# MLP stage of a decoder block: scaled rows of all pairs but the first transposed by DMA instead of TensorE

**Profiler page.** The page is one execution under the profiler, slowest core; times in us unless marked ns, Lnnn a source line. Parts: engine busy times, 40 slices in busy tenths (PEclk is TensorE's granted clock), DMA queues, the critical chain, the costliest instruction groups (busy, mean ns, idle before and its releaser), DMA issues.

```text
span 2152.8 us, 50805 instructions; the slowest of 8 cores (2135.9 to 2152.8 us)
## 1 busy us (share of the span) xinstructions
PE 2088.8 (97%) x17539; PEld 1474.6 (68%) x17712; DVE 830.4 (39%) x1575; ACT 759.4 (35%) x1868; POOL 708.7 (33%) x1168
## 2 busy tenths in 40 slices
PE   6999999999999799999999999999999999999998
PEld 3556676777767677877787766666666666666665
DVE  4876777777676333333333411111111111111110
ACT  4545555555554222222222232333233332222221
POOL 4202222222221222232232344444444444444432
PEclk9999999999999999999999999999999999999999
DMA  9945555565565856767865641101111111110000
GB/s 170 193 96 125 130 137 127 134 135 127 133 134 114 157 108 156 169 128 155 171 137 133 181 165 40 40 30 40 40 40 40 40 41 40 40 40 21 21 21 21
DMA packets 224696, 213.66 MB, mean 99 GB/s; under 512 B 161344, under 2 KB 169664, under 8 KB 223424
## 3 DMA queue, kind: packets, MB, share of 16 engines
q1 hardware_dynamic: 199744, 168.97, 27.7%
q0 software_dynamic: 24128, 40.38, 13.6%
q10 hardware_dynamic: 576, 1.05, 0.2%
HBM read 158.18 MB, written 62.91 MB: 103 GB/s over the span
## 4 chain that ended last, share of the span: by engine, by line
PE 87%; DMA 4%; POOL 4%; issue 3%; ACT 1%; DVE 1%; SPq 0%; POOLq 0%; DVEq 0%; ACTq 0%
PE bank L1417 20%; PE bank L526 17%; PE bank L1400 15%; PE bank L540 11%; PE bank L534 9%; PE bank L1141 5%; POOL uT L1516 3%; DMA xb<-xprev 2%; PE bank L343 2%; PE bank L333 1%; DMA wo<-w_out 1%; PE bank L642 1%; PE bank L648 1%; PE bank L675 1%; PE bank L685 1%
## 5 line engine op out<-in xcount | busy, mean ns | idle before, releaser
L1400 PE MATMUL bank<-cxT,wup 128*128 128x256 bf16 x4096 | 457.6, 273 | 6.6 <-ACT rr L1440 6.6
L1417 PE MATMUL bank<-wdn,uT 128*128 128x512 bf16 x2000 | 439.5, 379 | 2.5
L1400 PEld LDWEIGHTS bank<-cxT,wup 128*128 128x128 bf16 x4096 | 398.1, 98 | 60.1 <-issue 11.3
L1516 POOL TENSOR_TENSOR uT<-rr 128x256 bf16<-128x256 f32 x512 | 350.1, 692 | 101.6 <-ACT rr L1440 97.5
L1417 PEld LDWEIGHTS bank<-wdn,uT 128*128 128x128 bf16 x2048 | 200.3, 98 | 238.3
L1440 ACT ACTIVATE rr<-bank 128x256 f32<-128x256 f32 x512 | 196.3, 384 | 266.9 <-PE bank L1400 196.5
L1471 DVE SCALAR_TENSOR_TENSOR ctmp<-bank,dss,gpml 128x512 f32<-128x512 f32 x64 | 45.1, 747 | 540.6 <-POOL dss L1505 540.6
L540 PE MATMUL bank<-winA,xT 128*128 128x512 bf16 (+1 forms) x1225 | 244.5, 346 | 3.3
L526 PE MATMUL bank<-xTg,wg 128*128 128x256 bf16 x2048 | 235.8, 274 | 2.5 <-ACT sgr L1176 2.3
L526 PEld LDWEIGHTS bank<-xTg,wg 128*128 128x128 bf16 x2048 | 201.1, 98 | 29.9 <-issue 2.8
L534 PE MATMUL bank<-xT,winA 128*128 128x128 bf16 x3336 | 202.4, 219 | 0.0
(11 more groups left out here) (111 smaller groups left out, 2213.5 us busy)
## 6 DMA issues: line engine op xcount, KB each, us to landing
xin<-x SPq DMA_DIRECT2D x32, 512.0 KB, 5.0
xres<-x SPq DMA_DIRECT2D x32, 512.0 KB, 5.9
out<-xres SPq DMA_DIRECT2D x32, 512.0 KB, 4.5
cx<-out SPq DMA_DIRECT2D x16, 1024.0 KB, 5.1
out<-cx SPq DMA_DIRECT2D x32, 512.0 KB, 2.6
xb<-xprev POOLq DMA_DIRECT2D x16, 512.0 KB, 17.1
xT_s<-xT SPq DMA_DIRECT2D x32, 256.0 KB, 2.1
ret_s<-ret SPq DMA_DIRECT2D x32, 256.0 KB, 2.3
```

What stands on the lines that cost most here:

```text
L1400: ins = pe.matmul(bank[n % 3][:, 0:256], lhsT=wup[:, k, ft * 128:(ft + 1) * 128], rhs=cxT[g % 2][:, k, :], start=(k == 0), stop=(k == 7))
L1417: ins = pe.matmul(bank[4 + 2 * cc + ct][:], lhsT=uT[:, ff, cc * 128:(cc + 1) * 128], rhs=wdn[:, ff, ct * 512:(ct + 1) * 512], start=(ff == ...
L1516: pool.tensor_tensor(out=uT[:, ft, :], in0=rr[n % 2][:], in1=rr[n % 2][:], op=ALU.mult).then_inc(po_u, 1)
```

**Starting point.**

| what | value |
|---|---|
| time, median | 2147.4 us |
| profiled execution, its own time | 2154.34 us |
| profiled execution, span of the slowest core | 2152.8 us |
| spans of the 8 cores | 2135.9 to 2152.8 us |
| mean granted TensorE clock | 0.994 to 0.997 |
| TensorE busy (matmuls) | 2088.8 us, 97% |
| GpSimd, ScalarE, VectorE busy | 33%, 35%, 39% |
| chain that ended last: TensorE | 87% |
| `down` matmuls (L1417) and `up` matmuls (L1400) on that chain | 20% and 15% |

**Task.**

```python
# per token row x of 1024 values, after the two mixers (retention and windowed attention)
h = rmsnorm(x, pre_mlp_norm)            # x * rsqrt(mean(x*x) + eps) * gain
u = square(relu(h @ w_up))              # 1024 -> 4096
x = x + rmsnorm(u @ w_down, post_mlp_norm)   # 4096 -> 1024
```

**Patch.** For chunks 2 to 31 the transposes on TensorE and the copies on VectorE are gone. In their place SyncE issues one DMA transpose for each chunk, from `cxs` in SBUF to its half of `cxT` in SBUF, after it has issued the load of rows three pairs ahead and before it waits for the present pair's results to store. The pair's two transposes wait for `cxs` to be written and for the buffer of `cxT` to be free (the `up` two pairs earlier), and from chunk 3 on each also waits for the transpose before it to land. `up` of a pair waits for its transposes in place of VectorE's copies, and whoever overwrites `cxs` from chunk 4 on waits for the transpose that read it. Chunks 0 and 1, turned at the end of the second stage, stay on TensorE.

```diff
@@ -284,6 +284,7 @@
     ld_wup = [sem("ld_wup%d" % i) for i in range(4)]
     ld_wdn = [sem("ld_wdn%d" % i) for i in range(8)]
     ld_cx = [sem("ld_cx%d" % i) for i in range(4)]
+    ld_cxT = [sem("ld_cxT%d" % i) for i in range(2)]
     st_out = [sem("st_out%d" % i) for i in range(4)]
     ac_css, po_cms, po_crs, ve_cxs, pe_ctr, ve_cxT = [
         sem(n) for n in ("ac_css", "po_cms", "po_crs", "ve_cxs", "pe_ctr", "ve_cxT")]
@@ -298,6 +299,11 @@
         e.wait_ge(ve_S, 4 * NT)
         e.wait_ge(po_gn, NT)
         e.wait_ge(po_sb, NT)
+
+    def wait_cxT(e, c):
+
+        g, cc = divmod(c, 2)
+        e.wait_ge(ld_cxT[g % 2], 32 * ((g + 1) // 2) - 16 + 16 * cc)
 
     def after_first_stores(e):
         for i in range(3):
@@ -1101,11 +1107,8 @@
     def pe_prep(pe, c):
 
         pe.wait_ge(ve_cxs, c + 1)
-        if c < 2:
-            pe.wait_ge(ve_btmp, 2 * (NT - 3) + 2)
-        else:
-            pe.wait_ge(ve_cxT, c)
-        pe_transposes(pe, bankh[6 + c if c < 2 else 3], cxs[c % 2], pe_ctr)
+        pe.wait_ge(ve_btmp, 2 * (NT - 3) + 2)
+        pe_transposes(pe, bankh[6 + c], cxs[c], pe_ctr)
 
     def pe_second(pe):
         def merge(g, j):
@@ -1160,7 +1163,10 @@
             if c >= 4:
                 act.wait_ge(po_cms, c - 3)
             if c >= 2:
-                act.wait_ge(pe_ctr, c - 1)
+                if c < 4:
+                    act.wait_ge(pe_ctr, c - 1)
+                else:
+                    wait_cxT(act, c - 2)
                 act.wait_ge(ve_cxs, c - 1)
             act.activation(out=cxs[c % 2][:], in_=cx[g % 4][:, cc, :], func=AF.Square,
                            accum_out=css[c % 4][:, 0:1]).then_inc(ac_css, 1)
@@ -1201,18 +1207,17 @@
 
     def dve_prep(dve, c):
         dve.wait_ge(po_crs, c + 1)
-        if c >= 2:
+        if 2 <= c < 4:
             dve.wait_ge(pe_ctr, c - 1)
+        elif c >= 4:
+            wait_cxT(dve, c - 2)
         dve.scalar_tensor_tensor(out=cxs[c % 2][:], in0=cx[c // 2 % 4][:, c % 2, :], scalar=css[c % 4][:, 2:3], in1=gpl[:],
                                  op0=ALU.mult, op1=ALU.mult).then_inc(ve_cxs, 1)
 
     def dve_prepT(dve, c):
-        g, cc = divmod(c, 2)
         dve.wait_ge(pe_ctr, c + 1)
-        if g >= 2:
-            dve.wait_ge(pe_up, 32 * (g - 1))
-        dve.tensor_copy(out=cxT[g % 2][:, :, cc * 128:(cc + 1) * 128],
-                        in_=bankh[6 + c if c < 2 else 3][:, 0:1024].rearrange("p (k t) -> p k t", k=8)).then_inc(ve_cxT, 1)
+        dve.tensor_copy(out=cxT[0][:, :, c * 128:(c + 1) * 128],
+                        in_=bankh[6 + c][:, 0:1024].rearrange("p (k t) -> p k t", k=8)).then_inc(ve_cxT, 1)
 
     def dve_second(dve):
         after_first(dve)
@@ -1389,7 +1394,10 @@
         pe.wait_ge(ve_t2, 4 * NG)
 
         def up(g, f0, f1):
-            pe.wait_ge(ve_cxT, 2 * g + 2)
+            if g == 0:
+                pe.wait_ge(ve_cxT, 2)
+            else:
+                wait_cxT(pe, 2 * g + 1)
             for ft in range(f0, f1):
                 n = 32 * g + ft
                 if g == 0 and ft % 8 == 0:
@@ -1419,13 +1427,7 @@
                     ins.then_inc(pe_dn, 1)
 
         for g in range(NG):
-            up(g, 0, 20)
-            if g + 1 < NG:
-                pe_prep(pe, 2 * g + 2)
-            up(g, 20, 25)
-            if g + 1 < NG:
-                pe_prep(pe, 2 * g + 3)
-            up(g, 25, 32)
+            up(g, 0, 32)
             down(g)
 
     def act_third(act):
@@ -1481,8 +1483,6 @@
             if g + 1 < NG:
                 dve_prep(dve, 2 * g + 2)
                 dve_prep(dve, 2 * g + 3)
-                dve_prepT(dve, 2 * g + 2)
-                dve_prepT(dve, 2 * g + 3)
             if g == 0:
 
                 dve.wait_ge(ve_x1, 2 * NT)
@@ -1521,6 +1521,17 @@
             inv_root_out(2 * g + 1)
 
     def sp_third(sp):
+        def rows(c):
+
+            g, cc = divmod(c, 2)
+            sp.wait_ge(ve_cxs, c + 1)
+            if g >= 2:
+                sp.wait_ge(pe_up, 32 * (g - 1))
+            if c >= 3:
+                wait_cxT(sp, c - 1)
+            sp.dma_start_transpose(out=cxT[g % 2][:, :, cc * 128:(cc + 1) * 128], in_=cxs[c % 2][:]
+                                   ).then_inc(ld_cxT[g % 2], 16)
+
 
         for i in range(2):
             sp.wait_ge(st_x1[i], 16 * (NT // 2))
@@ -1530,6 +1541,9 @@
                 if g >= 1:
                     sp.wait_ge(st_out[(g + 3) % 4], 32 * ((g + 3) // 4))
                 sp_pair(sp, g + 3)
+            if g + 1 < NG:
+                rows(2 * g + 2)
+                rows(2 * g + 3)
             for cc in range(2):
                 c = 2 * g + cc
                 sp.wait_ge(ve_co, 2 * c + 2)
```

**Predicted.** The prediction took TensorE to bound the kernel in the MLP: 30 blocks of transposes at 0.44 us leave its queue, 13.2 us, with copies and DMA transposes counting nothing, so 2147.4 - 13.2 = 2134 us, range 2126 to 2144 us.

**Effect.** The edit saved 0.54% of the run time.

The changed kernel takes 2136.47 us, against 2147.48 us before: a ratio of 0.9946, 95% interval 0.9934 to 0.9958, which is 9.0 to 14.2 us less. Each kernel ran five times and fell once into a slower state of the chip: the times are medians of all five runs, the ratio is of the other four.

What follows compares the result with a forecast made beforehand.

Steps and rivals of the forecast that it cites:

- VectorE's copies worth nothing: In the MLP: VectorE's 30 copies go too, but VectorE mostly waits in this stage, so removing them saves nothing.
- The DMA transposes free: In the MLP: 30 added DMA transposes, 3.1 us each, land before `up` needs them; their traffic is small, DMA queues nearly empty.
- The slack of about 40 us: Last rows scaled at 2037.7 us plus 1.6, their `up` begins about 2087; two transposes take 6 us, leaving about 40.
- The other side: In the MLP: transposes stuck in SyncE's queue or disturbing TensorE's reads cost 15 pairs 1.5 us each, 22.5 in all: 2157 us.

**Why the prediction was right.**

- **Main cause.** The MLP became 13.4 us shorter because 240 transposes left TensorE's queue, and TensorE is what the MLP waits for: its `up` waited for another engine 6.6 us in 884.4 before and 6.5 after. With only those transposes put back, unread, while the DMA transposes went on feeding `up`, the MLP took 884.3 us again (medians of the cores: 884.3 before, 870.9 after) and the kernel the time of before (ratio 1.0003, interval 0.9992 to 1.0013).
- **The size.** The forecast took 0.44 us for a block of eight transposes, from the start of the block to the start of the next, and came to 30 x 0.44 = 13.2 us. The MLP shows 13.4 us, 0.447 us a block. The records' 219 ns for one transpose would have given 240 x 0.219 = 52.6 us: a record shows the whole passage of a pipelined instruction, not what it holds the queue for. The Trainium skill ("TensorE: Matmul & The Clock Gate", Part 4: PE-mode transpose) gives about 275 ns for one transpose in a kernel's context, which would be an estimated 66 us here. Its counterpart in the trace is the record of 219 ns; a transpose in a block holds the queue for 0.055 us, and the measurement decides.
- **VectorE's copies worth nothing.** Right. Ahead of its copies and of the work after them VectorE waited 742.5 us before and 751.5 after, so the 20.7 us of copies were never what the stage waited for. With TensorE's transposes put back and the copies still out, the kernel took the time of before.
- **The DMA transposes free.** Right within 1.0 us. Without any transpose after the first pair the MLP took 869.9 us, with the DMA transposes 870.9, and that 1.0 us stands in two pairs that are longer by as much in the kernel before. They were forecast to land in 3.1 us each; on the slowest core they took 3.0 to 9.3, with a median of 4.2, longer than forecast where a load of rows was issued just ahead, and it did not matter.
- **The slack of about 40 us.** Right. The last two transposes are issued by 2025.1 us and land 3.0 us later, at 2028.1, and the `up` that needs them begins at about 2070.4 (its last matmul starts at 2098.3, an `up` takes some 28 us): 42 us. The Trainium skill ("DMA: Bandwidth & Descriptors", Rules for kernel authors) says to issue a DMA early, compute, and wait late. The trace agrees: issued this early, the transposes made `up` wait for no DMA. With the same transposes issued late in the pair, between its two stores, the MLP took 876.2 to 879.3 us, and 5 to 8 us of the 13.4 were lost.
- **The other side,** transposes stuck in SyncE's queue or disturbing TensorE so that each pair loses 1.5 us, did not come: `up` waited for no DMA, and its waits for ScalarE stayed at 6.5 us against 6.6.
- **The kernel's time,** forecast at 2134 us, came out at 2136.47: it moved by 11.0 us, less than the 13.4 us of the MLP. The slowest core decides it; in the profiled executions the cores reached the MLP 17 us apart before and 11 after, and the slowest core after lost 1.7 us of the MLP to a dip of its granted clock. How much of the difference each of these makes is not shown. The interval of the ratio, 9.0 to 14.2 us, holds both numbers.

**What to carry to other kernels.**

On the engine that bounds a stage, price a block of pipelined instructions by the distance from its start to the start of the next block: the records of single instructions would have put this change at four times its worth. Work moved from that engine to the DMA queues was free here because its inputs were ready some 40 us before its result was wanted, and it was issued then. Check the waits of everyone that reuses its source buffer too: with the transfer issued late, most of the loss came through ScalarE, which waited to overwrite that buffer, and little through TensorE's own wait for the result. Measure such a change by the length of its own stage on every core: after the change six of eight cores agreed on it within 0.2 us and the other two showed a dip of the clock, while the kernel's time scattered by some 3 us from run to run.

**What the runs showed of the hardware.**

A DMA transpose of a 128x1024 bf16 chunk from SBUF to SBUF landed in 3.0 to 3.1 us for the last pair, with no load issued ahead of it. Over all pairs the median was 3.3 to 4.2 us, by core, but it mixes two kinds. The first transpose of a pair took 8.0 to 10.1 us in the first pair of transposes, where two 1024 KB loads are issued just ahead of it, 5.5 to 8.0 us where one load is issued some 0.6 us ahead, and 3.0 to 3.3 us in the last two pairs, which have none. The second, issued when the first has landed, took 3.0 to 5.1 us. Issued late in the pair, away from that load, the medians were 3.3 to 3.4 us and the longest 5.2 to 5.5. That the load is what stretches them was not tried by itself.

Two of eight cores lost 1.7 us of the MLP to the clock at its start. On core 4 (columns: stretch, its length, busy time of the engines, granted clock, share of the DMA engines, GB/s):

```profile
1237.00:1245.00 8.00, 5.83 (x51) 4.54 (x48) 2.77 (x2) 2.73 (x9) 6.81 (x10) 1.00 1.00 350
1245.00:1250.00 5.00, 4.89 (x30) 3.79 (x31) 0.00 (x0) 1.82 (x5) 3.08 (x6) 0.66 0.97 385
1250.00:1255.00 5.00, 5.00 (x48) 4.48 (x47) 0.00 (x0) 2.06 (x7) 3.46 (x6) 1.00 0.46 136
```

The granted clock is 0.66 of full as a mean of the 5 us after a stretch in which TensorE was idle for about 2 us of 8, so part of it ran at 1.2 GHz, the lower of the two levels; before and after it the clock is 2.4 GHz. Core 0 has the same idle times and no such dip, and before the change no core had one in the MLP. The run with TensorE's transposes put back shows such a dip on four cores, the one with the late issue on five, and the one without transposes after the first pair on none, so these executions do not show what decides it.
